# Tile-wise turning of x, a first gather in two stages, a down bias in three row groups and an earlier scatter in a mixture-of-experts layer

## The edit

- SyncE issues x tile 0, half of the first unit pair of w_in, x tiles 1 and 2, and the other half, in one queue and without a wait; before, ScalarE's queue loaded x and SyncE waited for its first tile. TensorE turns tile 0, does four of its products, turns tiles 1 and 2 and goes on. The turned tiles leave PSUM by tile, half by VectorE and half by ScalarE.
- The choice of experts, the ranks and `pick` are made for tiles 0 and 1 first and gathered into banks 6 and 7, then for tile 2, gathered into banks 4 and 5. ScalarE copies the first part to xT and VectorE adds the second. The transposes that filled TensorE's waits here are gone. The third tile's second normalisation is done by ScalarE and GpSimd instead of VectorE.
- The down biases stand in three groups of 32 rows, one for each tile, so the first combine multiplies 32 rows at a time, and the clearing of `y` and `back` is gone.
- In all turns but the first, the combine follows the pair's first gate-up step; before, it followed the second.

```diff
@@ -350,11 +353,11 @@
-            def fill_z(k):
+            def fill_z(k, halves=(0, 1)):
 
...
                 c0, w = block_cols(BLOCKS[k])
-                for half in range(2):
+                for half in halves:
                     fill(UNIT_OF[k] + half, win[:, 4 * half:4 * half + 4, c0:c0 + w], 4 * w)
@@ -369,8 +372,17 @@
-            sp.wait_ge(x_in[0], 16)
-            for k in range(6):
+            def load_x(t):
+
+                src = I["x_prompt"][0, t * P:(t + 1) * P, :] if t < 2 else I["x_sample"].rearrange("b s d -> (b s) d")
+                sp.dma_start(x[:, t, :], src).then_inc(x_in[t], 16)
+
+            load_x(0)
+            fill_z(0, (0,))
+            load_x(1)
+            load_x(2)
+            fill_z(0, (1,))
+            for k in range(1, 6):
                 fill_z(k)
@@ -524,18 +536,16 @@
-            pool.wait_ge(d_ready, NG)
-            pool.wait_ge(logits_done, 4)
-            G.memset(y[:], 0.0).then_inc(rows_zero, 1)
-            G.memset(back[:], 0.0).then_inc(rows_zero, 1)
+            pool.wait_ge(g2_in, 16)
+            pool.wait_ge(scaled_out, 1)
+            G.tensor_tensor(h2[:, 2, :].rearrange("p (c q) -> p q c", c=KC), sq2[:, :].rearrange("p (q c) -> p q c", c=KC),
+                            g2row[:, :].rearrange("p (q c) -> p q c", c=KC), ALU.mult).then_inc(h2_ready, 1)
+
 
...
             act.dma_start(cst[:], I["c_keep"]).then_inc(cst_in, 16)
-            for t in range(NT):
-                src = I["x_prompt"][0, t * P:(t + 1) * P, :] if t < 2 else I["x_sample"].rearrange("b s d -> (b s) d")
-                act.dma_start(x[:, t, :], src).then_inc(x_in[t], 16)
             act.dma_start(g1[:], I["norm1_g"][0].rearrange("(p c) -> p c", c=KC)).then_inc(cst_in, 16)
@@ -545,13 +555,14 @@
-            square_sum(0)
-            square_sum(1)
             act.wait_ge(cst_in, 32)
-            for c in range(0, KC, 2):
-                act.wait_ge(ht_turned, c + 1)
-                A.activation(hT[:, c, :], bank[c][:, 0:TOK], ACT.Copy, scale=g1[:, c:c + 1]).then_inc(ht_ready_a, 1)
-            square_sum(2)
+            for t in range(NT):
+                act.wait_ge(ht_turned, 2 * t + 2)
+                for c in range(4):
+                    last = A.activation(hT[:, 4 + c, t * P:(t + 1) * P], bank[HT_BANKS[t] + 1][:, c * P:(c + 1) * P],
+                                        ACT.Copy, scale=g1[:, 4 + c:5 + c])
+                last.then_inc(ht_ready_a, 1)
+                square_sum(t)
             act.wait_ge(sumsq_done, NT)
@@ -711,8 +722,8 @@
             act.dma_start(bgn[:], I["b_gate_up"][0]).then_inc(bgu_in, 16)
-            act.wait_ge(rows_zero, 2)
-            act.dma_start(y[0:E, :], I["b_down"][0]).then_inc(bdn_in, 16)
+            for t in range(NT):
+                act.dma_start(y[E * t:E * t + E, :], I["b_down"][0]).then_inc(bdn_in, 16)
@@ -742,9 +753,13 @@
             x1_out(2)
+            act.wait_ge(rs2_ready, 1)
+            act.wait_ge(sumsq2, NT)
+            A.activation(sq2[:], x[:, 2, :], ACT.Copy, scale=rsx2[:, 2:3]).then_inc(scaled_out, 1)
             A.activation(table, eps, ACT.Exp)
-            for t in range(NT):
-                act.wait_ge(top_ready, 1)
+            def choice_exp(t):
+
+                act.wait_ge(top_ready, 1 + t // 2)
                 A.activation(rt[:, 1, t * E:(t + 1) * E], rt[:, 0, t * E:(t + 1) * E], ACT.Exp,
@@ -754,14 +769,19 @@
+            choice_exp(0)
+            choice_exp(1)
             act.wait_ge(bgu_turned, 1)
...
             for half in range(2):
-                gathered_out(0, half)
+                act.wait_ge(gathered_early, half + 1)
+                A.activation(xT[:, 4 * half:4 * half + 4, :], bank[6 + half][:, :].rearrange("p (c s) -> p c s", c=4),
+                             ACT.Copy).then_inc(xt_early, 1)
+            choice_exp(2)
             act.wait_ge(gt_turned, 1)
-            A.activation(back[0:E, :, :], bank[4][0:E, 0:TOK].rearrange("e (t q) -> e t q", t=NT), ACT.Copy).then_inc(back_ready, 1)
-            act.wait_ge(bdn_in, 16)
+            A.activation(back[0:NT * E, 0, :], bank[4][0:NT * E, 0:P], ACT.Copy).then_inc(back_ready, 1)
+            act.wait_ge(bdn_in, 16 * NT)
             act.sem_inc(rows_ready, 2)
@@ -817,9 +837,10 @@
             dve.wait_ge(cst_in, 32)
-            for c in range(1, KC, 2):
-                dve.wait_ge(ht_turned, c + 1)
-                V.tensor_scalar(hT[:, c, :], bank[c][:, 0:TOK], g1[:, c:c + 1], None, ALU.mult).then_inc(ht_ready_v, 1)
+            for t in range(NT):
+                dve.wait_ge(ht_turned, 2 * t + 1)
+                V.tensor_tensor(hT[:, 0:4, t * P:(t + 1) * P], bank[HT_BANKS[t]][:, :].rearrange("p (c q) -> p c q", c=4),
+                                bc(g1, 0, [(1, 4), (0, P)]), ALU.mult).then_inc(ht_ready_v, 1)
             dve.wait_ge(rms_done, 1)
@@ -1032,53 +1053,76 @@
             x1_out(2)
-            second_norm(2)
+            dve.wait_ge(rms2, NT)
+            V.reciprocal(rsx2[:, 2:3], rsx2[:, 2:3]).then_inc(rs2_ready, 1)
+            dve.wait_ge(rs2_ready, 1)
 
             lg, ex, sel, eq, pre = (rt[:, m, :] for m in range(5))
+            ranks = rank[:, :, :].rearrange("p t e -> p (t e)")
+            need3 = small[:, 71:74]
             V.memset(rt[:, 5, 0:E], 0.0)
-            dve.wait_ge(h2_ready, NT)
-            dve.wait_ge(route_done, NT)
...
+                return ap.rearrange("p (t e) -> p t e", e=E)
+
+            def choose(t0, t1):
+
+                n, c = t1 - t0, slice(t0 * E, t1 * E)
+                dve.wait_ge(route_done, t1)
+                for t in range(t0, t1):
+                    last = V.scalar_tensor_tensor(lg[:, t * E:(t + 1) * E], bank[ROUTE_BANKS[t]][:, t * E:(t + 1) * E], rsx2[:, t:t + 1],
+                                                  brow[:], ALU.mult, ALU.add)
+                step(last)
+                for t in range(t0, t1):
+                    last = V.max(small[:, 8 + 8 * t:16 + 8 * t], lg[:, t * E:(t + 1) * E])
+                step(last)
+                need_row = bc(small, 71 + t0, [(1, n), (0, E)])
+                kth_row = bc(small, 8 + 8 * t0 + TOPK - 1, [(8, n), (0, E)])
+                V.tensor_scalar(small[:, 68 + t0:68 + t1], bc(small, 8 + 8 * t0, [(8, n)]), -1.0, None, ALU.mult).then_inc(top_ready, 1)
+                V.tensor_tensor(tiles(sel[:, c]), tiles(lg[:, c]), kth_row, ALU.is_gt)
+                step(V.tensor_tensor(tiles(eq[:, c]), tiles(lg[:, c]), kth_row, ALU.is_equal))
+                step(V.tensor_reduce(need3[:, t0:t1], tiles(sel[:, c]), AX.X, ALU.add))
+                V.tensor_scalar(need3[:, t0:t1], need3[:, t0:t1], -1.0, float(TOPK), ALU.mult, ALU.add)
+                for t in range(t0, t1):
+                    own = slice(t * E, (t + 1) * E)
+                    last = V.tensor_tensor_scan(pre[:, own], ones_like(eq[:, own]), eq[:, own], 0.0, ALU.mult, ALU.add)
+                step(last)
+                step(V.tensor_tensor(tiles(pre[:, c]), tiles(pre[:, c]), need_row, ALU.is_le))
+                step(V.tensor_tensor(eq[:, c], eq[:, c], pre[:, c], ALU.mult))
+                V.tensor_tensor(sel[:, c], sel[:, c], eq[:, c], ALU.add).then_inc(sel_ready, 1)
+                dve.wait_ge(sel_ready, 1 + t0 // 2)
+                if t0 == 0:
+                    V.tensor_copy(rt[:, 5, E:2 * E], sel[:, 0:E]).then_inc(prior_ready, 1)
+                    V.tensor_tensor(rt[:, 5, 2 * E:3 * E], sel[:, 0:E], sel[:, E:2 * E], ALU.add).then_inc(prior_ready, 1)
+
+            def pick_first(t0, t1, b, done):
+
+                n, c = t1 - t0, slice(t0 * E, t1 * E)
+                dve.wait_ge(rank_done, 1 + t0 // 2)
+                step(V.scalar_tensor_tensor(ranks[:, c], bank[b][:, 0:n * E], 1.0, sel[:, c], ALU.add, ALU.mult))
+                V.tensor_tensor(pick[:, t0:t1, :, :], bc(cst, C_IO, [(0, n), (0, 2), (1, SLOTS)]),
+                                bc(rank, t0 * E, [(E, n), (1, 2), (0, SLOTS)]), ALU.is_equal).then_inc(done, 1)
+
+            def moved_on(n, pair):
+
+                here = bc(rank, pair * 2, [(E, NT), (1, 2)])
+                V.tensor_scalar(here, here, -float(SLOTS), None, ALU.add).then_inc(rank_moved, 1)
+                dve.wait_ge(rank_moved, n + 1)
 
...
                 dve.wait_ge(pick_ready, n + 1)
-                here = bc(rank, pair * 2, [(E, NT), (1, 2)])
-                V.tensor_scalar(here, here, -float(SLOTS), None, ALU.add).then_inc(rank_moved, 1)
-                dve.wait_ge(rank_moved, n + 1)
+                moved_on(n, pair)
+
+            choose(0, 2)
+            pick_first(0, 2, 0, pick_early)
+            choose(2, NT)
+            pick_first(2, NT, 1, pick_ready)
+            dve.wait_ge(pick_early, 1)
+            dve.wait_ge(pick_ready, 1)
+            moved_on(0, 0)
@@ -1086,8 +1130,13 @@
-            pick_slots(0, 0)
-
+            for half in range(2):
+                dve.wait_ge(xt_early, half + 1)
+                dve.wait_ge(gathered, half + 1)
```

(133 more changed lines are left out.)

2 lines of the change are left out of this document (removed).

## The computation

```
h = rmsnorm(x, norm1_g);  z = h @ w_in                    # 4420 columns: u | q | k | v | indexer | gates
x = x + (sigmoid(g_pool) * (pool_mix(u) @ w_branch_pool)
         + sigmoid(g_attn) * (sparse_attention(q, k, v) @ w_branch_attn)) @ w_out
h = rmsnorm(x, norm2_g)
logits = h @ w_router + b_router                          # 32 experts
top_val, top_idx = top_k(logits, 4);  gates = softmax(top_val)
for each token's expert e:                                # SwiGLU with limits
    gu = h @ w_gate_up[e] + b_gate_up[e]                  # 1024 -> 2048
    g = min(gu[:1024], 7);  u = clip(gu[1024:], -7, 7)
    a = g * sigmoid(1.702 * g) * (u + 1)
    x = x + gate * (a @ w_down[e] + b_down[e])            # 1024 -> 1024
```

## The kernel as it stood

| what | value |
|---|---|
| time, median of 3 runs | 1279.22 us (1277.95 to 1281.56) |
| the profiled execution's own time | 1278.04 us |
| span of its profile | 1276.2 us |
| TensorE matmul busy | 1236.6 us (97%) |
| TensorE weight load busy | 566.2 us (44%) |
| VectorE busy | 329.5 us (26%) |
| ScalarE busy | 176.0 us (14%) |
| GpSimd busy | 35.2 us (3%) |
| moved by DMA | 443.27 MB, mean 347 GB/s |
| chain that ended last, by engine | PE 72%, DMA 23%, issue 2% |

### Its profile

The page is one execution under the profiler, slowest core; times in us unless marked ns, Lnnn a source line. Parts: engine busy times, 40 slices in busy tenths (PEclk is TensorE's granted clock), DMA queues, the critical chain, the costliest instruction groups (busy, mean ns, idle before and its releaser), DMA issues.

```text
span 1276.2 us, 14300 instructions
## 1 busy us (share of the span) xinstructions
PE 1236.6 (97%) x5839; PEld 566.2 (44%) x5839; DVE 329.5 (26%) x596; ACT 176.0 (14%) x352; POOL 35.2 (3%) x39
## 2 busy tenths in 40 slices
PE   8999999999999999999999999999999999999998
PEld 5454556444734434343443434343434434343433
DVE  0295322031321403121230312121221304121213
ACT  3212323001211101010110101010101101010101
POOL 3111110000000000000000000000000000000000
PEclk9999999999899999999999999999999999999999
DMA  9333234429598999999999999999999999999995
GB/s 311 124 110 119 75 117 153 140 75 387 201 367 363 430 417 429 428 427 428 429 429 427 428 428 428 428 429 430 427 428 427 428 429 431 428 427 428 426 427 230
DMA packets 46991, 443.27 MB, mean 347 GB/s; under 512 B 5075, under 2 KB 6891, under 8 KB 21070
## 3 DMA queue, kind: packets, MB, share of 16 engines
q1 hardware_dynamic: 44174, 436.88, 82.2%
q0 software_dynamic: 1296, 2.99, 0.7%
q10 hardware_dynamic: 1488, 2.92, 0.7%
HBM read 439.24 MB, written 3.53 MB: 347 GB/s over the span
## 4 chain that ended last, share of the span: by engine, by line
PE 72%; DMA 23%; issue 2%; PEld 1%; SPq 0%; DVE 0%; ACT 0%; PEldq 0%; ACTq 0%; DVEq 0%
PE bank L1601 21%; DMA ring<-in_w_gate_up 20%; PE bank L1198 14%; PE bank L1647 13%; PE bank L1531 5%; PE bank L1571 4%; PE bank L1472 3%; PE bank L1425 3%; DMA near<-in_w_gate_up 2%; PE bank L1578 2%; PEld bank L1601 1%; DMA ring<-in_w_in 0%; PE bank L1656 0%; PE bank L1669 0%; PE bank L1489 0%
## 5 line engine op out<-in xcount | busy, mean ns | idle before, releaser
L1601 PE MATMUL bank<-near,xT 128*64 128x512 f32 x1280 | 449.5, 598 | 21.0 <-DMA ring<-in_w_gate_up 12.2
L1601 PE MATMUL bank<-ring,xT 128*64 128x512 f32 x768 | 336.6, 600 | 7.5 <-PE bank L1647 3.8
L1601 PEld LDWEIGHTS bank<-near,xT 128*64 128x64 f32 x1280 | 136.4, 137 | 229.5 <-issue 218.3
L1647 PE MATMUL bank<-near,aT 128*64 128x512 f32 x656 | 226.6, 595 | 1.8 <-DVE aT L1144 1.8
L1086 DVE TENSOR_TENSOR x<-x,bank 128x512 f32<-128x512 f32 x102 | 70.0, 687 | 487.3 <-PE bank L1571 486.0
L1198 PE MATMUL bank<-ring,hT 128*128 128x512 f32 (+1 forms) x432 | 181.6, 577 | 1.6 <-DMA ring<-in_w_in 1.6
L1647 PE MATMUL bank<-ring,aT 128*64 128x512 f32 x368 | 162.8, 595 | 0.0
L1601 PEld LDWEIGHTS bank<-ring,xT 128*64 128x64 f32 x768 | 99.8, 138 | 88.1 <-issue 88.0
L1198 PEld LDWEIGHTS bank<-ring,hT 128*128 128x128 f32 x432 | 80.7, 190 | 91.7 <-issue 85.7
L1647 PEld LDWEIGHTS bank<-near,aT 128*64 128x64 f32 x656 | 68.4, 137 | 105.6 <-issue 102.6
L775 ACT ACTIVATE gu<-bank 128x512 f32<-128x512 f32 x48 | 28.7, 597 | 541.1 <-PE bank L1601 541.1
(11 more groups left out here) (264 smaller groups left out, 661.1 us busy)
## 6 DMA issues: line engine op xcount, KB each, us to landing
near<-in_w_gate_up SPq DMA_DIRECT2D x78, 2048.0 KB, 24.0
ring<-in_w_gate_up SPq DMA_DIRECT2D x48, 2048.0 KB, 24.2
near<-in_w_down SPq DMA_DIRECT2D x38, 2048.0 KB, 26.6
ring<-in_w_down SPq DMA_DIRECT2D x22, 2048.0 KB, 26.2
ring<-in_w_in SPq DMA_DIRECT2D x16, 1024.0 KB, 7.5
near<-in_w_down SPq DMA_DIRECT2D x6, 1024.0 KB, 8.7
ring<-in_w_out SPq DMA_DIRECT2D x4, 1024.0 KB, 6.7
near<-in_w_gate_up SPq DMA_DIRECT2D x4, 1024.0 KB, 24.9
```

Source lines behind the costliest of these rows:

```text
L1601: last = T.matmul(bank[n][64 * a:64 * a + 64, :], xT[:, w, 64 * a:64 * a + 64], slot_of(k + a, first)[:, 2 * FF * r + 512 * n:2 * FF * r + ...
L1647: last = T.matmul(bank[4 + n][64 * a:64 * a + 64, :], aT[:, 4 * h + c, 64 * a:64 * a + 64], slot_of(k + a, first)[:, D * c + 512 * n:D * c ...
```

## Timing with the edit

The kernel needs nearly the same time, 0.29% less.

| | median | runs | ratio to before, 95% interval |
|---|---|---|---|
| before | 1278.55 us (1277.16 to 1281.56) | 7 | |
| changed | 1274.54 us (1273.9 to 1277.75) | 7 | 0.9971 [0.9959, 0.9983] |

The change makes the kernel faster by 0.29%, about 3.7 us of 1278.55 (2.2 to 5.2 by the interval). The span went from 1276.2 to 1272.6 us.

The account below looks back on a forecast made before the run. The prediction took TensorE to bound the kernel up to about 345 us, then the weight stream at about 428 GB/s; 1.3 + 1 + 1.5 + 2.5, about 6.3 us off 1279.2, gave 1273.0 us, range 1268.0 to 1279.0.

Parts of the forecast that it names:

- The first combine in three row groups: First combine of the expert part: may shrink from about 5.4 us to under 3 us, counted as 1.5 us.
- The combine ahead of the second step in the later pairs: Last pair: the 5.35 us combine, moved ahead of the second step, fills its wait for weights; counted as 2.5 us.
- The start: Kernel start: four products run ahead of the other turnings, so the first products end about 1.3 us sooner, passed on whole.
- The routing: Between projection and first expert step: that step starts about 2 us sooner, less 1 us for the clock.
- The 1 us taken off for the clock: At the gather: 1 us deducted because the clock, already at 0.50 with filler transposes, loses those fillers.
- The strongest way to the other side: Half clock through gather and first expert step costs 8 us against 2 us; 1.3 us at the start lost; time 1281 us.

## Looking back

### Why the prediction was right in its direction and 2.6 us too large

Forecast were 1273.0 us and 6.3 us of gain; measured were 1274.54 us, a ratio of 0.9971 [0.9959, 0.9983], about 3.7 us. That is a gain of 0.29%, just short of the "faster by over 0.3%" that the prediction trusted most (0.68). The main cause of the gain is the combine rather than the start or the routing: a kernel with the new start and both changes to the combine, but the old routing, took 1275.45 us, one with the new start alone 1277.97 us, and one as before 1278.18 us. By the ratios the combine brings 2.7 us of the 3.7, with about 2.2 us to either side. What happened to each of the four terms:

- **The first combine in three row groups, counted at 1.5 us: right in the sum.** It went from 5.35 to 3.62 us, not to under 3 us as forecast, and with the 128 rows put back the kernel took 2.0 us more (ratio 0.9987 for 0.9971), with 2 us to either side. The reason it arrives whole is where it stands: the weight stream has holes there (57 GB/s on average from 345 to 350 us and 180 GB/s from 360 to 362 us, against about 428 later), and a transfer is issued when TensorE has freed its slot, so what TensorE does sooner lets a transfer start sooner. In every profile the stream ended 910.0 to 910.6 us behind the first expert step with three groups and 911.8 to 912.0 us with 128 rows. What kept it above 3 us, in part, is that VectorE adds the six outputs to x one by one (3.68 us without a gap): TensorE's fifth output waited for the first addition, 0.82 us at its weight load, where 0.24 us is usual.
- **The combine ahead of the second step in the later pairs, counted at 2.5 us: mis-sized; it measured 1.0 us** (the ratio rose from 0.9971 to 0.9979 with it undone). The times leave about 2 us to either side, but the stretch from the last bytes of the stream to the end agrees: 18.3 to 18.4 us in three profiles with the late combine, 17.3 us on average in five with the early one. I took the wait for weights in the last pair's second step, 2.24 us, as room to fill for nothing. The stream sets the pace there: that wait went, and TensorE waited for the stream again, 3.2 us ahead of the first down step. What remained of the gain hung on the clock: behind a wait ahead of it the down step began at half clock in three of five profiles (8.78 us; the stretch 17.6 to 18.2 us) and stayed at full in two (7.09 us; 16.0 and 16.7 us).
- **The start, counted at 1.3 us: not settled in size.** Alone it measured 0.5 us (ratio 0.9996 [0.9987, 1.0005]), and taken out of the changed kernel 2.9 us with an interval of about 2 us to either side, so that the two intervals overlap between about 0.8 and 1.7 us, and 1.3 us lies in both. The four products did run ahead of the other turnings, and the 296.59 us of prologue behind them handed on what they won. But they now stand so early that TensorE's clock, for which the prediction took nothing off here, was often at half. In four of six profiles TensorE showed half speed from the warm-up to the first of these products (the turning of the first tile took 1.97 us instead of 1.16 us), and in a fifth the clock fell just ahead of them; in these five the first block ended at 31.7 to 32.3 us, in the sixth at 30.43 us. With the old start it ended at 32.2 and 32.7 us. What decides between these was not settled.
- **The routing, 2 us less 1 us for the clock: the step that failed.** With the routing put back the kernel took 1275.45 us, 0.5 us more by the ratios with about 2.4 us to either side. From the end of the projection to the first expert step the old routing took 16.7 to 17.3 us in three profiles and the new one 17.1 to 18.4 us in four: no gain there, where 1 us was forecast. The gather did start 1.6 us sooner (9.4 us behind the projection's end instead of 11.0), but from its start to the first expert step it took 7.7 to 9.0 us instead of 5.6 to 6.3. By windows of 1 us TensorE's clock was at half for 3.5 to 6.1 us of that, with the old routing for 0.4 to 1.8 us; in the changed kernel such a window counts 7 passes of matmul at half clock and 12 to 13 at full. And the gather could have started sooner still. The prediction moved 1.98 us of normalisation off VectorE and took VectorE to be free. GpSimd did that product in 2.36 us, and for that time VectorE's chain stood still: an operation that otherwise takes 0.15 us took 2.18 us and ended 0.03 us behind GpSimd's. With GpSimd held back, the operation took 0.17 us, and another one, beside the product in its new place, took 2.10 us. The work was moved off the engine and stayed on the path. Even that cure brought nothing that the time shows (ratio 0.9972): TensorE had the bias turning ahead of the ranks, so that 0.8 us of the 2.0 arrived at the gather, and half of the gather ran at half clock.

The hold-up of VectorE agrees with the Trainium skill: its page "SBUF — State Buffer", section "Who interferes with whom", says that VectorE and GpSimd share a pair of ports as an exclusive lock, that a `tensor_scalar` in a 2-port mode contends with GpSimd, as does a `tensor_tensor` with both inputs in SBUF if GpSimd's operation reads SBUF, and that the second to issue blocks until the first is done. Here a `tensor_scalar` (2.18 us) and a `tensor_tensor` with both inputs in SBUF (2.10 us) ended with GpSimd's product of 2.36 and 2.38 us, which reads SBUF. In which mode the `tensor_scalar` ran, no profile shows; another, on 128x1 elements, took 0.15 us beside the product.

The 1 us taken off for the clock had the wrong reason, and it was too little: the gather, much of it at half clock, became 1.4 us longer at the least. The prediction tied it to the filler transposes that the change drops. With them and without them the clock fell behind the router's small products and stayed at half for 6 to 7 us in most profiles; with the routing put back, fillers and all, TensorE was busy throughout and the clock still at half from 335 to 340 us. In one profile, of the changed kernel with x loaded on ScalarE's queue again, it stayed down longest, to 344 us, and the stretch to the first expert step was the longest, 18.4 us. Why it rises later in one execution than in another was not settled.

The strongest way to the other side (half clock through the gather and the first expert step) did not come: in every profile the first expert step ran at full clock and took 7.0 to 7.1 us. The parts add up to about 4 us (2.0 for the row groups, 1.0 for the earlier combine, about 0.5 each for start alone and routing) against 3.7 measured. The intervals, 1 to 2.4 us to either side, allow no finer account; by the times alone the earlier combine, the new start on its own and the routing are each not told from nothing. So the direction, which was forecast with four gains, rests mainly on the two with the combine.

### What to carry to other kernels

Before counting a wait for a stream as room for other work, ask where the engine will wait next: here the stream set the pace, a wait of 2.24 us came back as one of 3.2 us, and only what came behind the last bytes was won. Work moved from VectorE to GpSimd need not be off the path: look for a small operation that suddenly takes as long as GpSimd's (here 2.18 us instead of 0.15 us). A stage that starts sooner can start in a stretch at half clock and take longer: here the gather started 1.6 us sooner and took at least 1.4 us more. A saving where the stream starves because slots come free late arrived whole: 1.7 us of TensorE's work were 1.2 to 2.0 us at the end of the stream.

### What the runs showed of the hardware that I had not expected

- The same short wait costs TensorE its clock in one execution and not in another. Behind idle stretches of 1.8 to 3.4 us ahead of the last pair's first down step the clock was at 0.50 in three profiles and stayed at 1.00 in two. In the kernel with GpSimd's product held back it fell behind 1.83 us; in three kernels with the combine behind the second gate-up step 1.83 us at the same place left it at 1.00.
- The granted clock of the profile seems incomplete in the first microseconds. In the kernel with GpSimd held back the windows show 1.00 at the start, while a weight load takes 0.34 us where later ones take 0.19 us, and the next comes 0.86 us behind it instead of 0.43 us. In the kernel with that later combine put back, weight loads of 0.34 us stand in windows at 0.50. TensorE's weight loads by the timeline:

```profile
9.39 0.34 PEld L1253 LDWEIGHTS bank<-ring,hT 128*128 128x128 f32 x1 [0.52 <-issue]
10.25 0.23 PEld L1253 LDWEIGHTS bank<-ring,hT 128*128 128x128 f32 x1 [0.52 <-issue]
10.72 0.19 PEld L1253 LDWEIGHTS bank<-ring,hT 128*128 128x128 f32 x1 [0.24 <-issue]
```

and the window over them:

```profile
9.00:10.00 1.00, 1.00 (x2) 0.34 (x1) 0.00 (x0) 0.99 (x2) 0.00 (x0) 1.00 1.02 395
```

- Three row groups of 32 rows took 3.62 us for the same output as 128 rows in 5.35 us, and VectorE's six additions that empty the banks took 3.68 us, so that TensorE had to wait for them.
